# Decoder layer with PEER experts: the last two gate columns behind the gathers, expert batches of two, filler matmuls

**Profiler page.** How to read it: one execution, slowest core, us unless ns; L and a number is a source line. 1 busy time by engine, 2 the same in 40 slices (tenths; PEclk the granted TensorE clock), 3 DMA queues, 4 the chain that set the end, 5 groups by cost and what they waited for, 6 DMA issues and landing times.

```text
span 371.2 us, 2738 instructions; the slowest of 8 cores (368.8 to 371.2 us)
## 1 busy us (share of the span) xinstructions
PE 225.5 (61%) x904; PEld 87.6 (24%) x904; DVE 223.8 (60%) x509; ACT 61.0 (16%) x121; POOL 68.8 (19%) x85
## 2 busy tenths in 40 slices
PE   2959999959695968862064564156425632554274
PEld 2324444312144634421011111011101110111021
DVE  0899994827758530876998585557753444344551
ACT  3681602410220231010100030000200000000011
POOL 3000000000000000462035432243224223434000
PEclk9979999969696996996559866886686568676868
DMA  7999999999999999999999999999999999999970
GB/s 198 354 343 342 344 350 343 346 327 340 333 337 349 340 340 348 341 340 332 325 345 335 338 346 337 346 340 335 326 344 299 344 340 345 347 344 342 321 267 33
DMA packets 17874, 121.09 MB, mean 326 GB/s; under 512 B 2114, under 2 KB 2370, under 8 KB 3908
## 3 DMA queue, kind: packets, MB, share of 16 engines
q0 software_dynamic: 9792, 67.11, 53.3%
q1 hardware_dynamic: 7776, 53.61, 42.6%
q10 hardware_dynamic: 292, 0.19, 0.2%
HBM read 120.64 MB, written 0.26 MB: 326 GB/s over the span
## 4 chain that ended last, share of the span: by engine, by line
DMA 67%; DVE 14%; PE 12%; issue 2%; POOL 2%; SPq 1%; ACT 1%; DVEq 0%; POOLq 0%; ACTq 0%
DMA ring<-stream 33%; DMA ring<-uv,row_idx 28%; PE psum L1115 8%; DMA ring<-uv,half_idx 7%; DVE ring L557 5%; DVE ring L805 3%; PE psum L887 2%; POOL ring L372 1%; SPq L326 1%; PE psum L1007 1%; DVE conv_u L817 1%; DVE ring L602 1%; PE psum L1028 1%; POOL ring L378 1%; SPq L317 0%
## 5 line engine op out<-in xcount | busy, mean ns | idle before, releaser
L1115 PE MATMUL psum<-ring,conv_u 128*64 128x512 f32 x256 | 89.6, 865 | 100.7 <-DVE conv_u L817 100.7
L805 DVE CUSTOM_DVE_ANT_0 ring<-ring,psum 128x1024 f32<-128x1024 f32 x64 | 77.3, 1220 | 67.2 <-DMA ring<-uv,row_idx 64.6
L372 POOL DMA_INDIRECT ring<-uv,row_idx x60 | 58.0, 967 | 259.6 <-DVE row_idx L784 147.9
L557 DVE CUSTOM_DVE_ANT_0 ring<-ring,silu_c 128x1024 f32<-128x1024 f32 x44 | 52.1, 1223 | 28.1 <-DMA ring<-stream 28.0
L1115 PEld LDWEIGHTS psum<-ring,conv_u 128*64 128x64 f32 x256 | 24.3, 198 | 165.6 <-DVE conv_u L817 114.4
L537 ACT ACTIVATE gelu<-dots 128x4 f32<-128x4 f32 x16 | 3.3, 205 | 161.3 <-DVE dots L805 161.3
L877 PE MATMUL psum<-ring,h_own 128*66 128x512 f32 x32 | 19.1, 749 | 8.3 <-DMA ring<-stream 8.3
L943 PE MATMUL psum<-hT,probs 128*128 128x512 f16 x64 | 16.8, 410 | 4.1 <-ACT hT L434 4.1
L1065 PE MATMUL psum<-ring,own 128*64 128x256 f32 (+1 forms) x96 | 16.8, 512 | 0.7 <-ACT own L510 0.7
L949 PE MATMUL psum<-rows,hT 128*128 128x512 f16 x64 | 15.5, 385 | 0.0
L897 PE MATMUL psum<-ident,mod 128*64 128x128 f32 x64 | 5.4, 315 | 7.7 <-DVE mod L572 7.7
(11 more groups left out here) (155 smaller groups left out, 253.5 us busy)
## 6 DMA issues: line engine op xcount, KB each, us to landing
ring<-stream SPq DMA_DIRECT2D x48, 1024.0 KB, 26.1
hT<-xT SPq DMA_DIRECT2D x4, 512.0 KB, 8.2
keys_sb<-keys SPq DMA_DIRECT2D x1, 1024.0 KB, 28.3
ring<-uv,row_idx POOLq DMA_INDIRECT x60, 25.0
ring<-uv,half_idx POOLq DMA_INDIRECT x8, 24.9
out<-tmp SPq DMA_DIRECT2D x1, 128.0 KB, 1.9
out<-tmp ACTq DMA_DIRECT2D x1, 128.0 KB, 2.0
par_sb<-par ACTq DMA_DIRECT2D x1, 48.5 KB, 6.2
```

The costliest lines, as they stand in the source:

```text
L372: pool.indirect_dma_start(out=block(n), out_offset=None, in_=uv, in_offset=bass.IndirectOffsetOnAxis(ap=row_idx[:, g, k:k + 1], axis=0)).t ...
L557: dve.tensor_tensor_reduce(out=w[:, D * j:D * j + D], in0=w[:, D * j:D * j + D], in1=silu, scale=1.0, scalar=0.0, op0=ALU.mult, op1=ALU.ad ...
L805: dve.tensor_tensor_reduce(out=w, in0=w, in1=bank(TWIN_BANK, 2), scale=1.0, scalar=0.0, op0=ALU.mult, op1=ALU.add, accum_out=dots[:, n // ...
L1115: ins = pe.matmul(bank(V_BANK)[OWN * a:OWN * a + OWN, :], w_diag[:, n // BATCH % 2, n % BATCH, :], w[:, BANK * a:BANK * a + BANK], start=( ...
```

**Starting point.**

| what | value |
|---|---|
| time, median of three runs | 375.47 us (373.38 to 376.43) |
| profiled execution: its own time, its span | 373.07 us, 371.2 us |
| spans of the eight cores | 368.8 to 371.2 us |
| PE, DVE, ACT, POOL busy | 61%, 60%, 16%, 19% |
| moved by DMA | 121.09 MB, mean 326 GB/s |
| weights stream and keys (hardware queue) | 53.61 MB |
| gathers (software queue) | 67.11 MB |
| chain that ended last | DMA 67%, DVE 14%, PE 12% |

**Reference program.**

```python
# D_MODEL 1024, SEQ 512, 8 PEER heads, 16 experts per token and head, 16384 experts
mod = (silu(c) @ ada_w + ada_b)[:, None, :]
sh1, sc1, g1, sh2, sc2, g2 = split(mod, 6)        # g2 is the final gate
h = rms_norm(x, mix_pre_gain) * (1.0 + sc1) + sh1
y = hybrid_mixer(h, w_in, conv_w, group_gain, w_out)
x = x + g1 * rms_norm(y, mix_post_gain)
h = rms_norm(x, ffn_pre_gain) * (1.0 + sc2) + sh2
# peer_ffn: q = h @ peer_wq; top 16 of 128 sub keys twice; top 16 of the 256 sums; eidx, gate g (softmax)
a = einsum("td,thkd->thk", h, u[eidx])
w = g * gelu(a)
y = einsum("thk,thkd->td", w, v[eidx])
x = x + g2 * rms_norm(y, ffn_post_gain)
```

**Change tried.** The last stream piece (gate columns 6 and 7) is no longer streamed. GpSimd loads the two columns, 0.5 MB each, behind all gathers, when block 52 has released its slot. Gate columns 0 to 5 are made into a row as before; the two last columns cover a quarter of the result (partitions 64 to 127, right half), and each is reduced, biased, scaled and spread by one matmul at the end. The other three quarters are multiplied, scaled and stored on their own, one of them by GpSimd. Batches have two blocks for four, with four weight buffers for two, and the last two blocks (for four) are gathered by halves. TensorE runs seven filler matmuls into an unused bank after each batch from block 53 to block 61.

```diff
+STREAMED = len(STREAM) - 1
-LAST_USE = RELEASED[len(STREAM) - RING:]
+LAST_USE = RELEASED[STREAMED - RING:STREAMED]
-BATCH = 4
+BATCH = 2
+W_BUFS = 8 // BATCH
 SPLIT = BLOCKS - BATCH
@@ sync @@
-            for n, (kind, j) in enumerate(STREAM):
+            for n, (kind, j) in enumerate(STREAM[:STREAMED]):
...
+            sp.wait_ge(s_first, 1)
+            sp.dma_start(out[:, 0:MID], tmp[:, 0:MID]).then_inc(s_out, 16)
             sp.wait_ge(s_fin, 1)
-            sp.dma_start(out[:, 0:HALF // 2], tmp[:, 0:HALF // 2]).then_inc(s_out, 16)
+            sp.dma_start(out[OWN:P, MID:HALF], tmp[OWN:P, MID:HALF]).then_inc(s_out, 16)
@@ gpsimd, behind the gathers @@
+            pool.wait_ge(s_vacc, BLOCKS - RING + 1)
+            for j in range(2):
+                pool.dma_start(block(BLOCKS)[:, D * j:D * j + D], last_gate[j]).then_inc(s_gate_in[j], 16)
+            low, right = slice(0, OWN), slice(MID, HALF)
+            pool.wait_ge(s_vgate, 1)
+            pool.wait_ge(s_nrstd, 3)
+            ch.link(pool.tensor_scalar(tmp[low, right], tmp[low, right], norm[low, 2:3], None, ALU.mult))
+            pool.tensor_tensor(out=tmp[low, right], in0=tmp[low, right], in1=x_sb[low, right], op=ALU.add
+                               ).then_inc(s_low, 1)
@@ scalar @@
             token_norm(2, bank(V_BANK), LAST_SUM_BANK)
-            act.wait_ge(s_fin, 2)
-            act.dma_start(out[:, HALF // 2:HALF], tmp[:, HALF // 2:HALF]).then_inc(s_out, 16)
+            act.wait_ge(s_nrstd, 3)
+            act.wait_ge(s_vgate, 2)
+            act.activation(tmp_sq[OWN:P, MID:HALF], bank(V_BANK)[OWN:P, MID:HALF], ACT.Copy, scale=norm[OWN:P, 2:3]
+                           ).then_inc(s_scaled, 1)
+            act.wait_ge(s_low, 1)
+            act.dma_start(out[0:OWN, MID:HALF], tmp[0:OWN, MID:HALF]).then_inc(s_out, 16)
@@ vector @@
-            for j in range(4):
+            for j in range(3):
                 ada_slot(GT2 + 2 * j)
...
+            def last_gate_column(j):
+                w, col = block(BLOCKS)[:, D * j:D * j + D], GT2 + 6 + j
+                dve.wait_ge(s_gate_in[j], 16)
+                dve.tensor_tensor_reduce(out=w, in0=w, in1=silu_c[:, :], ..., accum_out=mod[:, col:col + 1])
+                dve.wait_ge(s_ada, int(ADA_SEEN[-1]) - 1 + j)
+                dve.scalar_tensor_tensor(out=mod[:, col:col + 1], ..., op0=ALU.add, op1=ALU.mult).then_inc(s_mod, 1)
-            dve.wait_ge(s_rowev, 3)
+            last_gate_column(0)
+            dve.wait_ge(s_rowev, 4)
             dve.wait_ge(s_half, 3)
-            ch.link(dve.tensor_tensor(tmp[:, :], bank(V_BANK), rows[:, 3, :], ALU.mult))
+            dve.tensor_tensor(tmp[low, right], bank(V_BANK)[low, right], rows[low, 3, right], ALU.mult)
+            dve.tensor_tensor(tmp[:, left], bank(V_BANK)[:, left], rows[:, 3, left], ALU.mult)
+            last_gate_column(1)
             dve.wait_ge(s_nrstd, 3)
-            for a in range(2):
-                part = slice(HALF // 2 * a, HALF // 2 * a + HALF // 2)
-                dve.scalar_tensor_tensor(out=tmp[:, part], in0=tmp[:, part], scalar=norm[:, 2:3], in1=x_sb[:, part],
-                                         op0=ALU.mult, op1=ALU.add).then_inc(s_fin, 1)
+            dve.scalar_tensor_tensor(out=tmp[:, left], in0=tmp[:, left], scalar=norm[:, 2:3], in1=x_sb[:, left],
+                                     op0=ALU.mult, op1=ALU.add).then_inc(s_first, 1)
+            dve.wait_ge(s_scaled, 1)
+            dve.wait_ge(s_lrow, 2)
+            ch.link(dve.tensor_tensor(tmp[high, right], bank(ROW_BANK[3])[high, right], h2[high, right], ALU.mult))
+            dve.tensor_tensor(tmp[high, right], tmp[high, right], x_sb[high, right], ALU.add).then_inc(s_fin, 1)
@@ tensor @@
+            def keep_busy(times, spare=7):
+                for _ in range(times):
+                    pe.matmul(bank(spare)[:, 0:P], ident[:, :], ident[:, :], start=True, stop=True)
...
                 ins.then_inc(s_vacc, 1)
+                if n % BATCH == BATCH - 1 and BLOCKS - 12 <= n < BLOCKS - 1:
+                    keep_busy(7)
             add_halves(2, LAST_SUM_BANK)
+            for j in range(2):
+                pe.wait_ge(s_mod, 5 + j)
+                at, c = MID + P * j, GT2 + 6 + j
+                pe.matmul(bank(ROW_BANK[3])[OWN:P, at:at + P], mod[:, c:c + 1].to_broadcast([P, OWN]), ident[:, :],
+                          start=True, stop=True).then_inc(s_lrow, 1)
```

More of the change, by code:

```diff
@@ L41 @@
 HALF = D // 2
+MID = HALF // 2
 GROUPS = D // HD
@@ L74 @@
             26, 27, 31] + list(range(32, len(STREAM)))
+STREAMED = len(STREAM) - 1
 SLOT_OF, TURN_OF = list(range(RING)), [1] * RING
-for n in range(RING, len(STREAM)):
+for n in range(RING, STREAMED):
     SLOT_OF.append(SLOT_OF[RELEASED[n - RING]])
     TURN_OF.append(TURN_OF[RELEASED[n - RING]] + 1)
-LAST_USE = RELEASED[len(STREAM) - RING:]
+LAST_USE = RELEASED[STREAMED - RING:STREAMED]
 BLOCKS = PG * K16
-BATCH = 4
+BATCH = 2
 BATCHES = BLOCKS // BATCH
+W_BUFS = 8 // BATCH
 SPLIT = BLOCKS - BATCH
@@ L107, in link, with build @@
         self.settle()
-def build(nc, xT, par, conv_row, mask_row, keys, stream, uv, out):
+def build(nc, xT, par, conv_row, mask_row, keys, stream, last_gate, uv, out):
     with ExitStack() as ctx:
@@ L196, in build @@
         w_row = sb("w_row", [P, PG, K16])
-        w_diag = conv_u[:, 0, :].rearrange("p (r k t) -> p r k t", r=2, k=BATCH)
+        w_diag = conv_u[:, 0, :].rearrange("p (r k t) -> p r k t", r=W_BUFS, k=BATCH)
         half_f = sb("half_f", [P, BATCH])
@@ L273, in build @@
         s_vacc = sem("v_row_added")
-        s_fin = sem("out_ready")
+        s_gate_in = [sem(f"last_gate_in{j}") for j in range(2)]
+        s_lrow = sem("last_gate_spread")
+        s_scaled = sem("last_sums_scaled")
+        s_vgate = sem("gated_sums_ready")
+        s_first, s_low, s_fin = (sem(f"out_ready_{n}") for n in ("first", "low", "last"))
         s_out = sem("out_stored")
@@ L328, in _ @@
                     sp.dma_start(keys_sb[:, :, :], keys).then_inc(s_keys, 16)
+            sp.wait_ge(s_first, 1)
+            sp.dma_start(out[:, 0:MID], tmp[:, 0:MID]).then_inc(s_out, 16)
             sp.wait_ge(s_fin, 1)
-            sp.dma_start(out[:, 0:HALF // 2], tmp[:, 0:HALF // 2]).then_inc(s_out, 16)
-            sp.wait_ge(s_out, 32)
+            sp.dma_start(out[OWN:P, MID:HALF], tmp[OWN:P, MID:HALF]).then_inc(s_out, 16)
+            sp.wait_ge(s_out, 48)
         @program.gpsimd
@@ L529, in _ @@
             gate_exp(0)
-            modulation_row(3)
+            act.wait_ge(s_row, 4)
+            act.activation(rows[:, 3, 0:MID], bank(ROW_BANK[3])[:, 0:MID], ACT.Copy).then_inc(s_rowev, 1)
+            act.activation(rows[0:OWN, 3, MID:HALF], bank(ROW_BANK[3])[0:OWN, MID:HALF], ACT.Copy).then_inc(s_rowev, 1)
             gate_exp(1)
@@ L569, in scale_of, with gate_of @@
                                                 in1=par_sb[:, gain:gain + n], op0=ALU.add, op1=ALU.mult)
-            def gate_of(col, gain):
-                return dve.tensor_tensor(mod[:, col:col + 8], mod[:, col:col + 8], par_sb[:, gain:gain + 8], ALU.mult)
+            def gate_of(col, gain, n=8):
+                return dve.tensor_tensor(mod[:, col:col + n], mod[:, col:col + n], par_sb[:, gain:gain + n], ALU.mult)
             sq_sum = h2[:, :]
@@ L814, in weigh_batch @@
                 ch.link(dve.tensor_tensor(w_row[:, g, part], gelu[:, g, part], gate[:, g, part], ALU.mult))
-                if b >= 2:
-                    dve.wait_ge(s_vacc, (b - 1) * BATCH)
-                dve.tensor_tensor(w_diag[:, b % 2, :, :], twins[:, 0:OWN].unsqueeze(1).to_broadcast([P, BATCH, OWN]),
+                if b >= W_BUFS:
+                    dve.wait_ge(s_vacc, (b - W_BUFS + 1) * BATCH)
+                dve.tensor_tensor(w_diag[:, b % W_BUFS, :, :], twins[:, 0:OWN].unsqueeze(1).to_broadcast([P, BATCH, OWN]),
                                   w_row[:, g, part].unsqueeze(2).to_broadcast([P, BATCH, OWN]), ALU.mult
@@ L831, in _ @@
             choose(0)
-            for j in range(4):
+            for j in range(3):
                 ada_slot(GT2 + 2 * j)
-            ch.link(add_bias(GT2))
-            gate_of(GT2, PG2P).then_inc(s_mod, 1)
+            ch.link(add_bias(GT2, 6))
+            gate_of(GT2, PG2P, 6).then_inc(s_mod, 1)
             choose(1)
@@ L849, in _ @@
                         add_first_scores()
-                    elif step == 1:
+                    elif step == 2:
                         expert_round(later_g, 0)
-                    elif step == 2:
+                    elif step == 4:
                         key_round(later_g, 1)
                         add_scores()
-                    else:
+                    elif step == 6:
                         expert_round(later_g, 1)
@@ L858, in _ @@
                             split_last_rows()
-            dve.wait_ge(s_rowev, 3)
+            def last_gate_column(j):
+                w, col = block(BLOCKS)[:, D * j:D * j + D], GT2 + 6 + j
```

(40 more changed lines are left out.)

**Outcome.** Run time went up by 0.59%.

| | before | after |
|---|---|---|
| time, median of 15 runs each | 375.13 us (373.38 to 376.62) | 377.19 us (376.39 to 378.14) |
| ratio | | 1.0059, 95% interval 1.0041 to 1.0076 |
| profiled execution: time, slowest span | 373.07, 371.2 us | 376.93, 375.1 us |
| spans of the eight cores | 368.8 to 371.2 us | 372.9 to 375.1 us |
| moved by DMA, mean rate | 121.09 MB, 326 GB/s | 121.10 MB, 323 GB/s |

The change costs 0.6%. The two profiled executions lie 3.9 us apart and the medians 2.06 us: the profiled execution of before, at 373.07 us, was quicker than all 15 of the table.

A forecast was written before the change was run, and what follows sets the result against it. The prediction took the DMA engines to bound the kernel's end (busy 0.99, 338 GB/s); tail terms from the last u half row's landing at 358.15 summed to 368.8 for 371.2, 2.4 us less: 372.8 us, between 369.8 and 375.8.

The forecast's parts named there:

- the store takes 2.4: End of the kernel: the last store takes 2.4 us as before (368.76 to 371.2), from about 366.4 to 368.8.
- The last batch ends 3.4 us earlier: Last TensorE batch: 8 matmuls for 16, taken as 2.1 us for 5.35, so it ends at 362.3.
- the weights ready 0.2 us earlier: Before the last batch: dot product, GELU and weights done at about 360.15 with smaller weight tiles, for 360.35.
- The stretch from the last batch to the last store: Tail: half sums 363.1, product 0.7, last gate column's reduction 1.22 and 0.2, operations 0.45 and twice 0.35: about 366.4.
- The stream: Loads: 1 MB of gate weights moves behind the gathers, total bytes unchanged; gate columns land about when the last v rows did.
- the last u half row: Gathers near the end: by the count of bytes it still lands near 358.15.
- late fillers at the lower clock: Fillers after block 61 run past 360.15 by up to 3 us, last batch 3.4: about 377.5 us; held less likely.

**Why the prediction was wrong.**

The forecast was 372.8 us (369.8 to 375.8), from a sum that made the span 2.4 us shorter; the kernel got slower, 377.19 us for 375.13, ratio 1.0059 (1.0041 to 1.0076). In the traces the mean span of the eight cores grew by 4.0 us, so the sum was off by 6.4 us: 3.2 us at the end of the program, 2.1 us in the last batch of the experts, 1.1 us between the two.

**The main cause.** Giving a quarter of the final arithmetic to GpSimd put GpSimd's drain, the instruction with which it closes the program, behind the last store. In the changed kernel this drain takes 6.4 us on every core and ends 5.6 to 5.7 us after GpSimd's last operation; SyncE, which is done with its stores, waits 3.1 to 3.4 us for it, where it waited 0.1 to 0.2 us before. With that quarter on VectorE and all else as changed the ratio is 0.9992 (0.9956 to 1.0028): the whole loss is gone, and the rest of the change is worth nothing that can be measured. One GpSimd copy of 0.18 us at the end of the old kernel alone made it 1.0102 (1.0034 to 1.0170).

**The step that failed: "the store takes 2.4".** The prediction carried the time from the last VectorE operation to the end of the span over from the kernel before. It measured 5.6 us on the slowest core. On the mean of the cores, the time from the issue of the last store to the end grew from 2.23 to 5.47 us. The prediction gave GpSimd's part in the tail no time at all: the timeline before shows no late GpSimd work, and none of its rows prices it. GpSimd's drain stood in that trace, hidden, under the line of the program's end.

**"The last batch ends 3.4 us earlier" (365.7 to 362.3): mis-sized.** On the mean of the cores it ended 1.3 us earlier. The matmuls were as cheap as said (8 in 1.94 us for the 2.1 taken). But 365.7 was read on core 7, where the last batch ran at the lower clock (0.50 from 361 to 364); on the mean of the cores the 16 matmuls were done 4.8 us after their weights, for the 5.4 us there. On six of the eight cores its last matmuls had waited for v rows; one of these, core 4 of the kernel before:

```profile
360.02 1.08 PE L1115 MATMUL psum<-ring,conv_u 128*64 128x512 f32 x4 [0.36 <-DVE conv_u L817]
...
361.87 2.30 PE L1115 MATMUL psum<-ring,conv_u 128*64 128x512 f32 x8 [0.77 <-DMA ring<-uv,half_idx]
...
364.33 1.08 PE L1115 MATMUL psum<-ring,conv_u 128*64 128x512 f32 x4 [0.17 <-DMA ring<-uv,half_idx]
```

Fewer matmuls don't bring rows earlier: batches of two with fillers alone, on the old kernel, measured 1.0003 (0.9968 to 1.0039). Nor were the weights ready 0.2 us earlier, as forecast, but 0.6 us later on the mean of the cores (360.73 for 360.09).

**The stretch from the last batch to the last store: right in kind, forecast at half its growth.** The prediction put the second gate reduction on the path, behind the products that wait for the half sums of the norm, and had the tail from the end of the last batch about 1.0 us longer (4.1 us to the last operation, for 3.06). From the squares to the last store it grew by 2.1 us on the mean of the cores (3.05 to 5.13). One part of the missing 1.1 us is the first reduction, which the prediction gave no time: on five of the eight cores it ended about 0.7 us after the half sums were there, and this stretch took 5.29 to 5.50 us, for 4.58 to 4.79 on the other three. With GpSimd out of the tail, leaving the two reductions out took 1.4 us from the stretch on the mean of the cores (4.90 to 3.50) and brought the ratio from 0.9992 to 0.9926 (0.9897 to 0.9954). So they ate the gain of the earlier batch, even without the drain. The other part is the cut of the result into quarters: the sum had the stretch without its one reduction 0.4 us shorter than before, and with both reductions left out it was 0.45 us longer (3.50 for 3.05).

**The stream: right in kind.** The total of bytes stayed, DMA stayed full, and the first gate column landed about where the last v rows had: on the eight cores between 362.0 and 364.0 us, where before, on the six that waited for a v row, the last wait ended between 361.3 and 364.3. But the last u half row, forecast to land as before, was taken up 0.8 us later on the mean of the cores (358.75 for 357.97). Whether the change did that or the quick execution of before isn't known.

**The way to come out slower that was named, late fillers at the lower clock (377.5 us), was near in number and wrong in cause.** Fillers did stand before the last batch on three of the eight cores: its matmuls began 1.2 to 2.1 us after its weights were ready, on the slowest core 1.5 us (361.5 and 363.0). But the clock rose, and without fillers the changed kernel was no faster (1.0091, 1.0056 to 1.0127), nor was it once GpSimd was out of the tail (0.9997 without fillers, 0.9992 with).

**What stays open.** The mean spans of the profiled executions differ by 4.0 us and the medians by 2.06; the kernel before has one trace, of a quick execution. In it the slowest core was 1.0 us over the mean of the eight, where in its 45 executions beside the experiments that was 2.1 to 2.3 us on average, and in the 15 of the changed kernel 1.4 us. So the shares of the 4.0 us hold for the traces and not for the medians. Whether fillers are worth up to 1.5 us isn't settled either: without them the changed kernel measured 1.0091 for 1.0059, but with GpSimd out of the tail 0.9997 for 0.9992.

**What to carry to other kernels.**

Before giving an idle engine a last piece of work, look at what that engine does at the end of the program: an engine with early work and a hidden drain can be turned into the one that ends last, here even by a copy of 0.18 us. Read the tail on all cores, not the slowest alone, before pricing what a shorter batch brings: a wait on rows that are still in flight is not shortened by fewer matmuls. And work that is moved behind the last transfer comes to stand in the chain of one engine: here two reductions of 1.2 us each cost 1.4 us there.

**What the runs showed of the hardware.**

- GpSimd's drain at the end of the program ends 5.6 to 5.7 us behind its last compute operation, whether that is 0.18 us (a 128x1 copy: drain 5.84 us) or 0.72 us long (a 64x256 add: drain 6.40 us). The length of the drain differed by under 10 ns over the eight cores of each run. Drains of VectorE, ScalarE and SyncE in the same place took 0.46 to 0.85, 0.11 to 0.39 and 0.007 us. With gathers as its last work, GpSimd's drain ended at 366.0 on core 7 of the kernel before.
- The two GpSimd operations on 64x256 took 1.62 to 2.16 us (the multiplication by a column) and 0.71 to 0.72 us (the add) in the changed kernel; VectorE did both as one fused operation in 0.47 us. The Trainium skill, "GPSIMD Engine Reference", section "Elementwise — side-by-side cycle accounting", has a two-input add at N=2048 in float32 at 1.96 times VectorE's time. Here the add of 256 elements per partition took 0.72 us for VectorE's 0.42 to 0.48, 1.5 to 1.7 times as long, a little under that ratio.
- With fillers of seven 128x128 matmuls for every two blocks the granted clock from 350 to 360 us was 0.83 to 1.00 on the eight cores of the changed kernel; without them, and all else the same, it was 0.50 to 0.52 on seven cores and 0.82 on the eighth. With GpSimd out of the tail it was 0.83 to 1.00 with fillers and 0.50 to 0.70 without.
